# Linear attention's differences moved from GpSimd to VectorE, and Hyena's short convolution moved into the input projection

### What is the reference?

```python
def token_mixers(n, s0_fw, s0_bw, kern, w_in, lb, a_norm_w, conv_w, conv_b, hy_bias, w_pa, w_pb, w_out):
    p = n @ w_in
    ...
    o, s_fw, s_bw = hgrn2_bidir(q, v, logf_fw, k_fw, logf_bw, k_bw, s0_fw, s0_bw)
    ...
    u3 = short_conv(p[..., COL_HY:COL_MERGE], conv_w, conv_b)
    o_b = hyena(u3, kern, hy_bias)
    g_a, g_b = jnp.split(p[..., COL_MERGE:], 2, axis=-1)
    y = jax.nn.sigmoid(g_a) * (o_a @ w_pa) + jax.nn.sigmoid(g_b) * (o_b @ w_pb)

def step(s, inp):                        # inside hgrn2_chunk_scan
    qb, kb, vb, gb = inp
    cum = jnp.cumsum(gb, axis=2)
    diff = cum[:, :, :, None, :] - cum[:, :, None, :, :]
    decay = jnp.exp(jnp.where(within_scan, diff, -jnp.inf))
    scores = jnp.einsum('bhtsd,bhsd->bhts', qb[:, :, :, None, :] * decay, kb)
    ...

def short_conv(u, w, bias):              # 3 taps along the tokens
    l = u.shape[1]
    up = jnp.pad(u, ((0, 0), (1, 1), (0, 0)))
    out = bias
    for j in range(HYENA_SHORT):
        out = out + up[:, j:j + l] * w[j]
    return out
```

### What was edited?

The differences of linear attention are computed by VectorE: the first before the loop, the next one between the context state and the masks of each head-direction. The `gpsimd` block of the stage is gone. The chunks of the input projection are reordered, so that Hyena's three come right after v and the two forget gates; while the chunks after them are multiplied, VectorE makes the three taps of the short convolution, one operation to a tile, with the unused half of `H` as its intermediate buffer, and the result overwrites `HY`. Hyena's stage reads it there. The last chunk is now the output gate's, which ScalarE takes out.

```diff
--- before.py
+++ after.py
@@ -185,7 +185,7 @@
 FFN_CHUNKS = 18
 
 
-WIN_ORDER = [0, 1, 2, 8, 9, 10, 11, 3, 4, 5, 6, 7]
+WIN_ORDER = [0, 1, 2, 5, 6, 7, 8, 9, 10, 11, 3, 4]
 
 
 def first_block_chunks(t):
@@ -530,8 +530,9 @@
 
 
 
-WIN_KINDS = [("v", 0), ("f0", 0), ("f1", 0), ("merge", 0), ("merge", 4), ("merge", 8), ("merge", 12), ("q", 0), ("g", 0),
-             ("hy", 0), ("hy", 4), ("hy", 8)]
+WIN_KINDS = [("v", 0), ("f0", 0), ("f1", 0), ("hy", 0), ("hy", 4), ("hy", 8), ("merge", 0), ("merge", 4), ("merge", 8),
+             ("merge", 12), ("q", 0), ("g", 0)]
+CONV_FROM = 6 * DT + 5
 DVE_KINDS = ("v", "hy")
 
 
@@ -606,8 +607,8 @@
     ps, NH, NL = S["ps"], S["NH"], S["NL"]
     V, SG, MG, Q, G, HY = S["V"], S["SG"], S["MG"], S["Q"], S["G"], S["HY"]
     with ExitStack() as ctx:
-        high_ready, low_ready, tile_used, act_out, dve_out, *norm_sems = semaphores(
-            ctx, nc, " ".join(f"win_{s}" for s in ("high_ready low_ready tile_used act_out dve_out "
+        high_ready, low_ready, tile_used, act_out, dve_out, conv_step, *norm_sems = semaphores(
+            ctx, nc, " ".join(f"win_{s}" for s in ("high_ready low_ready tile_used act_out dve_out conv_step "
                                                    + Norm.SEMAPHORES + " " + Forget.SEMAPHORES).split()))
         forget_sems = norm_sems[-len(Forget.SEMAPHORES.split()):]
         norm_sems = norm_sems[:-len(forget_sems)]
@@ -661,9 +662,25 @@
                 c, at = divmod(q, DT)
                 if at == 4 and c and not by_dve[c - 1]:
                     take(c - 1)
+            take(len(WIN_KINDS) - 1)
 
         @block.vector
         def _(dve):
+            def short_convolution(i):
+                c, j = divmod(i, 3)
+                VA, VB = S["VA"], S["VB"]
+                w = VB[:, VB_CONVW + 12 * j + c:VB_CONVW + 12 * j + c + 1]
+                part = S["H"][:, c % DT, T:2 * T]
+                if j:
+                    dve.wait_ge(conv_step, i)
+                if j == 0:
+                    ins = dve.tensor_scalar(part, HY[:, c, 0:T], w, VA[:, VA_CONVB + c:VA_CONVB + c + 1], ALU.mult, ALU.add)
+                elif j == 1:
+                    ins = dve.scalar_tensor_tensor(part, HY[:, c, 1:T + 1], w, part, ALU.mult, ALU.add)
+                else:
+                    ins = dve.scalar_tensor_tensor(HY[:, c, 0:T], HY[:, c, 2:T + 2], w, part, ALU.mult, ALU.add)
+                ins.then_inc(conv_step, 1)
+
             def take(c):
                 kind, first = WIN_KINDS[c]
                 dve.wait_ge(tile_used, (c + 1) * DT)
@@ -684,7 +701,10 @@
                 c, at = divmod(q, DT)
                 if at == 4 and c and by_dve[c - 1]:
                     take(c - 1)
-            take(len(WIN_KINDS) - 1)
+                if 0 <= q - CONV_FROM < 36:
+                    if q == CONV_FROM:
+                        dve.wait_ge(dve_out, 4)
+                    short_convolution(q - CONV_FROM)
 
 
 def block_differences(eng, out, cum, size, backward):
@@ -721,10 +741,10 @@
         masks = S["N"][:, 0:4, :].rearrange("p a d -> p (a d)").rearrange("p (r l c) -> p r l c", r=2, l=NL)
         (masks_in, diff_ready, e_ready, ctx_decay, eb_ready, kd_ready,
          q_decay, kd_turned, kdt_ready, s0_made, s0_out, scores, prod_ready, cross_done, o_done, sq_ready,
-         summed, mean_ready, root_ready, head_done, act_step, dve_step, pool_step) = semaphores(
+         summed, mean_ready, root_ready, head_done, act_step, dve_step) = semaphores(
             ctx, nc, " ".join(f"hg_{s}" for s in """masks_in diff_ready
             e_ready ctx_decay eb_ready kd_ready q_decay kd_turned kdt_ready s0_made s0_out scores prod_ready
-            cross_done o_done sq_ready summed mean_ready root_ready head_done act_step dve_step pool_step""".split()))
+            cross_done o_done sq_ready summed mean_ready root_ready head_done act_step dve_step""".split()))
         block = ctx.enter_context(nc.Block())
         HD = [(h, r) for h in range(HEADS_A) for r in range(2)]
 
@@ -787,22 +807,24 @@
                 dve.scalar_tensor_tensor(G[:, h, :], on[:], VA[:, VA_HNORM:VA_HNORM + 1], G[:, h, :],
                                          ALU.mult, ALU.mult).then_inc(head_done, 1)
 
+            def differences(x):
+                h, r = HD[x]
+                if x >= 2:
+                    dve.wait_ge(scores, 3 * (x - 1))
+                for l in range(NL):
+                    ins = block_differences(dve, EB[:, x % 2, l, :], cum[:, r, h, 0:T], 2 << l, r)
+                ins.then_inc(diff_ready, 1)
+
+            differences(0)
             for x in range(8):
                 merge_kq(x)
                 context_state(x)
+                if x < 7:
+                    differences(x + 1)
                 mask(x)
                 if x % 2 == 1 and x >= 3:
                     normalise(x // 2 - 1)
             normalise(3)
-
-        @block.gpsimd
-        def _(pool):
-            for x, (h, r) in enumerate(HD):
-                if x >= 2:
-                    pool.wait_ge(scores, 3 * (x - 1))
-                for l in range(NL):
-                    ins = block_differences(pool, EB[:, x % 2, l, :], cum[:, r, h, 0:T], 2 << l, r)
-                ins.then_inc(diff_ready, 1)
 
         @block.scalar
         def _(act):
@@ -1019,7 +1041,7 @@
     KS, OB, t = S["SG"][:], S["Q"], S["t"]
     with ExitStack() as ctx:
         sb = lambda n, s: ctx.enter_context(nc.sbuf_tensor(f"hm_{n}", s, F32))
-        u3 = S["N"][:].rearrange("p d t -> p (d t)")[:, 0:12 * T].rearrange("p (c t) -> p c t", c=12)
+        u3 = S["HY"][:, :, 0:T]
         zt = sb("zt", [P, TT, BW])
         Y = S["X"][:].rearrange("p a (b n) -> p (a b) n", b=2)
         ta, tb = sb("ta", [P, 2, BW]), sb("tb", [P, 2, BW])
@@ -1038,18 +1060,6 @@
         @block.vector
         def _(dve):
             step = Chain(dve, dve_step)
-            conv_w = lambda j, c: VB[:, VB_CONVW + 12 * j + c:VB_CONVW + 12 * j + c + 1]
-            for c in range(12):
-                ins = dve.tensor_scalar(u3[:, c, :], HY[:, c, 0:T], conv_w(0, c),
-                                        VA[:, VA_CONVB + c:VA_CONVB + c + 1], ALU.mult, ALU.add)
-            step(ins)
-            for j in (1, 2):
-                for c in range(12):
-                    ins = dve.scalar_tensor_tensor(u3[:, c, :], HY[:, c, j:j + T], conv_w(j, c), u3[:, c, :],
-                                                   ALU.mult, ALU.add)
-                if j == 1:
-                    step(ins)
-            ins.then_inc(z_ready, 1)
             for o in range(2):
                 z = u3[:, 0:4, :]
                 for tt in range(TT):
@@ -1068,7 +1078,7 @@
                 dve.tensor_tensor(Y[:, 2:4, :], ta[:], tb[:], ALU.add).then_inc(y_ready, 1)
                 dve.wait_ge(conv_done, o + 1)
                 if o:
-                    dve.wait_ge(z_ready, 2)
+                    dve.wait_ge(z_ready, 1)
                 for c in range(4):
                     b = VA[:, VA_HYB + 4 * o + c:VA_HYB + 4 * o + c + 1]
                     ins = dve.scalar_tensor_tensor(ta[:, c // 2, (c % 2) * T:(c % 2 + 1) * T], z[:, c, :], b,
@@ -1083,7 +1093,8 @@
             for o in range(2):
                 if o == 0:
                     pe.wait_ge(bases_in, 32)
-                pe.wait_ge(z_ready, o + 1)
+                if o:
+                    pe.wait_ge(z_ready, 1)
                 for tt in range(TT):
                     for c in range(4):
                         ins = pe.transpose(ps[:, tt, c * P:(c + 1) * P], u3[:, c, tt * P:(tt + 1) * P], ident[:])
```

### What does the profiler show before the change?

The page is one execution under the profiler, slowest core; times in us unless marked ns, Lnnn a source line. Parts: engine busy times, 40 slices in busy tenths (PEclk is TensorE's granted clock), DMA queues, the critical chain, the costliest instruction groups (busy, mean ns, idle before and its releaser), DMA issues. The chain is left out here.

```text
span 2842.0 us, 30561 instructions
## 1 busy us (share of the span) xinstructions
PE 2412.2 (85%) x12817; PEld 1650.1 (58%) x12817; DVE 1073.5 (38%) x2183; ACT 602.6 (21%) x1001; POOL 51.2 (2%) x135
## 2 busy tenths in 40 slices
PE   5889999799664789959867899899698678999996
PEld 2358888689663689947864443334278654433342
DVE  2333235446556345642763321111227633111112
ACT  0142234445220034621210110111112101100110
POOL 0000000000330000000000000000000000000000
PEclk8989999999887899979989899999899898999998
DMA  9832232225201054443003899999740038999996
GB/s 337 320 130 89 83 118 82 89 89 178 104 1 45 1 177 150 164 140 114 25 15 144 339 430 430 430 430 430 285 150 30 16 124 340 430 430 430 431 430 253
DMA packets 131286, 599.25 MB, mean 211 GB/s; under 512 B 11708, under 2 KB 24326, under 8 KB 105734
## 3 DMA queue, kind: packets, MB, share of 16 engines
q1 hardware_dynamic: 129990, 591.96, 52.4%
q10 hardware_dynamic: 1152, 5.24, 0.5%
HBM read 594.03 MB, written 3.15 MB: 210 GB/s over the span
## 5 line engine op out<-in xcount | busy, mean ns | idle before, releaser
L138 DVE TENSOR_TENSOR n_w_low<-weights,n_w_high 128x512 fp32r<-128x512 f32 (+1 forms) x376 | 250.2, 668 | 356.9 <-ACT n_w_high L132 356.6
L151 PE MATMUL ps<-n_NH,n_w_high 128*128 128x256 f32 (+1 forms) x1056 | 345.3, 327 | 18.0 <-DVE n_w_low L138 17.8
L151 PE MATMUL ps<-n_NL,n_w_high 128*128 128x256 f32 (+1 forms) x1056 | 344.0, 326 | 0.0
L151 PE MATMUL ps<-n_NH,n_w_low 128*128 128x256 f32 (+1 forms) x1056 | 343.9, 326 | 0.0
L132 ACT ACTIVATE n_w_high<-weights 128x512 fp32r<-128x512 f32 (+1 forms) x376 | 229.4, 615 | 385.7 <-PE ps L151 384.4
L2502 PE MATMUL ps<-more,XT 128*64 128x512 f32 x1120 | 296.0, 594 | 11.0 <-DMA weights<-in_moe_w_up 7.2
L2502 PE MATMUL ps<-weights,XT 128*64 128x512 f32 x928 | 255.6, 598 | 7.9 <-DMA weights<-in_moe_w_up 7.3
L151 PEld LDWEIGHTS ps<-n_NH,n_w_high 128*128 128x128 f32 x1056 | 201.9, 191 | 37.0 <-DVE n_NL L405 16.6
L151 PEld LDWEIGHTS ps<-n_NH,n_w_low 128*128 128x128 f32 x1056 | 201.8, 191 | 16.4
L151 PEld LDWEIGHTS ps<-n_NL,n_w_high 128*128 128x128 f32 x1056 | 201.9, 191 | 16.1
L2502 PEld LDWEIGHTS ps<-more,XT 128*64 128x64 f32 x1120 | 93.0, 137 | 171.0 <-issue 170.5
(11 more groups left out here) (531 smaller groups left out, 3389.5 us busy)
## 6 DMA issues: line engine op xcount, KB each, us to landing
more<-in_moe_w_up SPq DMA_DIRECT2D x38, 2048.0 KB, 31.7
more<-in_moe_w_down SPq DMA_DIRECT2D x38, 2048.0 KB, 28.4
weights<-in_moe_w_gate SPq DMA_DIRECT2D x32, 2048.0 KB, 29.2
more<-in_moe_w_gate SPq DMA_DIRECT2D x32, 2048.0 KB, 30.9
weights<-in_moe_w_up SPq DMA_DIRECT2D x26, 2048.0 KB, 29.5
weights<-in_moe_w_down SPq DMA_DIRECT2D x26, 2048.0 KB, 29.1
weights<-in_w_in SPq DMA_DIRECT2D x20, 2048.0 KB, 8.3
weights<-in_mod_w SPq DMA_DIRECT2D x18, 2048.0 KB, 16.9
```

Of the source, the lines that this page charges most:

```text
L138: dve.tensor_tensor(low, self.source(q), high.bitcast(F32), ALU.subtract).then_inc(self.low_ready, 1)
L151: ins = pe.matmul(out, a, b, start=(first and i == 0), stop=(last and i == 2))
```

### What were the times without the change?

| | |
|---|---|
| time, median of 3 | 2843.98 us (2842.3 to 2847.06) |
| profiled execution: its time / span of the profile | 2843.73 us / 2842.0 us |
| busy: PE, DVE, ACT, POOL | 2412.2, 1073.5, 602.6, 51.2 us |
| end of the input projection, 690 to 738 us | PE busy 47.84, DVE 23.54, ACT 22.19 us |
| linear attention, 760 to 875 us | PE busy 81.18, DVE 69.41, ACT 23.52, POOL 37.60 us; granted clock 0.81 |
| GpSimd's first difference | starts at 740.2 us |
| short convolution in Hyena's stage | VectorE, 888.81 to 902.5 us |

### What did the forecast say?

VectorE and TensorE taking turns were taken to bound linear attention, a full TensorE the input projection. Linear attention -13, Hyena -3.7 and input projection -0.5 summed to -17 us, so 2827 us, between 2818 and 2836.

### Faster or slower?

The edit saved 0.74% of the run time.

| | before | changed |
|---|---|---|
| time, median | 2844.52 us (2842.3 to 2847.06) | 2823.89 us (2819.93 to 2828.74) |
| span of the profiled execution | 2842.0 us | 2821.6 us |

The ratio is 0.9926, with a 95% interval from 0.9911 to 0.9941: the kernel became 0.7% faster, some 21 us. Timed a second time, further down, the ratio was 0.9917 [0.9889, 0.9944].

What follows compares the result with a forecast made beforehand.

Steps and rivals of the forecast that it cites:

- the contention between the two engines: Linear attention: VectorE's merges take 6.1 us while GpSimd runs, 3.2 us without it; removing GpSimd's work returns about 11 us.
- the DMA wait: Start of Hyena: without the convolution, the transposes wait for the bases' DMA and start near 899 us, giving 3.7 us.
- Merges slowed down by GpSimd: Linear attention: four merges of the slow kind each get 2.8 us shorter without GpSimd's work, about 11 us returned.
- The first head-direction: Start of linear attention: VectorE makes the differences in 3.3 us without the 4.0 us stall; done about 6 us sooner.
- Differences on VectorE in the wait for the scores: Linear attention: 3.3 us of differences per head-direction mostly fill VectorE's waits; seven times some 0.6 us remain, +4 us.
- Hyena, forecast -3.7 us: Start of Hyena: transposes no longer wait for the convolution but for the bases; 3.7 us gained, not the convolution's 14 us.
- Input projection, forecast -0.5 us: Input projection: 36 convolution operations on half-idle VectorE cost nothing; fewer ScalarE table changes may return 1 us; summed as -0.5.

### Why was the prediction right, and where it was off?

The forecast was 2827 us, 17 us faster, in a range from 2818 to 2836; 2823.9 us was measured, about 21 us faster (2822.2 us and 26 us when timed again). The direction, the contention between the two engines and the DMA wait came out as forecast, but one term had the wrong sign and one loss was missing. That the time came so near is in part luck: cut at the same events, the three changed stages together became 27.2 us shorter where the forecast had 17.2. The misses were about -10 us in one term of linear attention, -2 us in the input projection and +3 us in Hyena, and some 6 us of the gain were hidden in the first pair of traces by a later arrival at the first of these stages.

The main cause is in linear attention, 147.9 us before and 123.8 us after: VectorE's merges no longer run beside GpSimd's operations, the first head-direction is ready sooner, and the differences on VectorE lie in a wait for TensorE. With the differences moved to VectorE alone, and all else as before, the stage took 124.7 us, and the kernel fell from 2848.8 to 2827.4 us. Its parts:

- Merges slowed down by GpSimd, forecast -11 us. Four merges of 6.1 us became four of 3.2 us: -11.4 us, as forecast. Shown by experiment: with GpSimd making the same differences beside the changed kernel, into a buffer that nobody reads, linear attention took 140.8 us in place of 123.8 (8.7 us of that in four merges, 5.9 us in two sets of differences, the rest in waits). The profile tells this before any run: where two engines are busy at the same time, compare the pitch of one's operations with a stretch in which the other is idle (0.41 against 0.20 us here). The Trainium skill ("SBUF — State Buffer", section "SBUF: two separate sides") says that VectorE and GpSimd share one pair of ports as an exclusive lock, held for a whole instruction, which a VectorE operation with two SBUF inputs needs as well when GpSimd's reads SBUF. Where the two took turns, one operation of each per 0.41 us, the trace agrees. In one place it does not: one operation of VectorE took 4.0 us while ten of GpSimd ran one behind the other, longer than a lock held for one instruction; there the measurement decides.
- The first head-direction, forecast -6 us. From the first difference to the end of the first merge it took 14.9 us before and 8.5 us after: -6.3 us.
- Differences on VectorE in the wait for the scores, forecast +4 us. This is the step that failed. The forecast took a wait of 2.5 us from one row, put no number to the second mask's wait, and had 0.6 us left over seven times; with the second mask's wait, 0.56 us in the trace, its own sum 3.3 - 2.5 - 0.56 would have left 0.2 us. The rest of linear attention's gain is 24.1 - 11.4 - 6.3 = 6.4 us, so the term was not +4 but about -6. Seven sets of differences cost 7 x 3.24 = 22.7 us, but the waits for the scores sank by 25.2 us (27.9 to 2.7), that for the context state by 2.0 us and that for the turned keys in front of it by 0.4 us; the rest is in smaller gaps. The single row was no typical one: of the seven head-directions that got a set of differences, five had a first wait of 2.9 to 3.1 us, and the second was up to 1.2 us, because TensorE ran at half its clock there. The sum of the waits of these seven, 25.8 us, would have given about -3 us: the right sign, and half of the size.

The first two masks of the kernel before, each with its wait for the scores:

```profile
761.37 1.23 DVE L774 TENSOR_TENSOR hg_prod<-ps,N 128x1024 f32<-128x1024 f32 x1 [3.12 <-PE ps L854]
763.36 1.22 DVE L774 TENSOR_TENSOR hg_prod<-ps,N 128x1024 f32<-128x1024 f32 x1 [0.76 <-PE ps L854]
```

TensorE's clock shows in stretches from the end of the context state into the scores. First the kernel before, in the first three head-directions, then the changed one, in the first three and the fifth (the granted clock is the third number from the end):

```profile
757.90:761.40 3.50, 3.50 (x19) 3.50 (x18) 0.32 (x2) 0.00 (x0) 0.00 (x0) 0.50 0.02 5
773.40:776.20 2.80, 2.80 (x19) 2.80 (x18) 0.30 (x2) 0.00 (x0) 0.00 (x0) 0.66 0.01 3
788.30:791.70 3.40, 3.40 (x18) 3.40 (x18) 0.29 (x1) 0.61 (x1) 0.00 (x0) 0.50 0.00 0
```

```profile
755.30:758.70 3.40, 3.40 (x23) 3.40 (x22) 3.36 (x17) 0.00 (x0) 0.00 (x0) 0.68 0.02 5
766.80:770.20 3.40, 3.40 (x33) 3.40 (x32) 3.40 (x18) 0.00 (x0) 0.00 (x0) 1.00 0.00 0
778.00:781.50 3.50, 3.50 (x34) 3.50 (x33) 3.43 (x17) 0.00 (x0) 0.00 (x0) 1.00 0.03 7
808.90:812.30 3.40, 3.40 (x18) 3.40 (x18) 3.37 (x17) 0.00 (x0) 0.00 (x0) 0.53 0.00 0
```

Before, such stretches had 0.50 to 0.66 in seven of the eight head-directions, so 1.2 GHz for all or much of them. In the changed kernel five of the eight are at 1.00, 2.4 GHz: those whose short merge follows right on the masks of the head-direction before. The first, the fifth and the seventh, where TensorE stood idle for longer, stay at 0.53 to 0.68. TensorE waited 30.5 us for the merges' keys in all, 47.9 before. So the shorter merge pays twice: once itself, and once in faster matmuls behind it. Over the stage the granted clock rose from 0.78 to 0.84 and PE's busy time fell by 8.9 us for the same instructions. The runs line up the same way: with GpSimd's spare work beside the changed kernel that wait was 40.6 us and the stage's clock 0.80; with the differences behind the masks they were 56.5 us and 0.76.

That the place matters as much as the engine was shown too: with the differences behind the masks in place of ahead of them, the scores' wait was back at 27.8 us, linear attention took 158.0 us, and the kernel took 2853.2 us beside 2848.8 us of the kernel before.

Hyena, forecast -3.7 us, because the transposes would then wait for the bases: from the first DMA's issue to the transposes it took 13.9 us before and 10.2 us after, and the trace names the DMA of the last base as what ended the wait. The forecast took that as gain, though, and the stage gave 3.0 us of it back: from the transposes on, the same matmuls took longer, at a granted clock of 0.83 for the stage in place of 0.85. The stage as a whole went from 135.8 to 135.1 us. The same loss of about 3 us showed with either part of the change alone, and it was there only once with both; a second profile of the kernel before had none of it. It needs no shorter pause: with the differences alone moved, the convolution still in its place and TensorE's pause in front of the transposes 20.0 us as before, the stage took 138.6 us. It needs no change in linear attention either: with the convolution alone moved that stage was as before, the pause 16.0 us, and the loss was there. What sets the clock at this place stays open.

Input projection, forecast -0.5 us: -2.4 us. The 36 operations of the convolution cost nothing, as forecast: VectorE's busy time rose from 102.8 to 115.8 us, while PE's stayed at 182. In the old order one wait of TensorE stood there, of 2.2 us, behind a stretch in which ScalarE loaded two tables and took the logarithms and a merge gate between two tiles; in the new order VectorE takes Hyena's columns there, ScalarE loads two tables less, and that wait is down to 0.5 us. That is 1.7 us of the 2.4; no run separates the order of the chunks from the tables, and where the rest went wasn't traced.

Together the three stages are 27 us shorter. The first comparison showed less, as the changed kernel's profile came 6 us later to the first of them than that of before. Between the second profiles (2845.9 and 2818.4 us) the difference is 27.5 us; there the changed kernel came 3.7 us later to the first stage and was 3.9 us quicker behind the last, so the two scatters cancel.

### What carries over to other kernels?

Work that GpSimd does "for free" beside VectorE was not free here, where both ran operations with two inputs in SBUF: compare the pitch of VectorE's operations with and without GpSimd beside them. If VectorE has a wait for another engine of about the same length, the work may cost nothing there, but only if it stands exactly in that wait; size the wait by its sum over the places that will be filled, and not by one row. When a stall behind a barrier is taken away, look for the next thing that ends the wait (here a DMA), and for what the clock gives back after it.

### What did the runs show of the hardware that was not expected?

- One VectorE operation that began while GpSimd was in the middle of its operations took 4.00 us, until GpSimd's last one was over (748.02 to 752.02 us, GpSimd's last begins at 751.45), while in other merges the two engines took turns, one operation each in 0.41 us. It happened at the same place in the second profile of the kernel before and in that of the convolution alone (3.99 us each), and not where GpSimd ran beside the changed kernel (0.54 us at most). What decides between the two wasn't tried.
- The same 368 matmuls of Hyena's stage took 96.4 us of PE's busy time before and 99.3 to 99.8 us with any part of the change, at a granted clock of 0.82 or 0.83 in place of 0.85, with a pause in front of them of 16.0 to 16.3 us and with one of 20.0 us alike.
